# Four dense dot products joined behind the last key scores, and low parts and U splits placed elsewhere, in a transformer layer with an expert table

### What does this kernel compute?

```python
def peer_ffn(h, lp):
    q = (h @ lp['peer_wq']).reshape(b, t, PEER_HEADS, PEER_DQ)
    s1 = jnp.einsum('bthd,hkd->bthk', q[..., :half], keys[0])
    s2 = jnp.einsum('bthd,hkd->bthk', q[..., half:], keys[1])
    v1, i1 = lax.top_k(s1, PEER_TOPK)
    v2, i2 = lax.top_k(s2, PEER_TOPK)
    ...
    top_s, pos = lax.top_k(cand, PEER_TOPK)
    gates = jax.nn.softmax(top_s, axis=-1)
    ...
        act = jnp.einsum('td,ted->te', xb, u_tab[eb])
        act = jax.nn.gelu(act, approximate=False) * gb
        return jnp.einsum('te,ted->td', act, v_tab[eb])
```

### What was edited?

The dense dot products of all four U blocks of step 0 are issued directly behind the last key scores, ahead of the transposes of the chosen pairs and of the gate loop, which becomes one loop. Blocks 0 and 1 of step 0 get places of their own, over the residual tile that has been stored by then, so their loads wait for that store and not for the last query; their high parts are placed ahead of the last head's queries in ScalarE's queue. Block 0 of step 1 is split by GpSimd ahead of the gate copies and not behind them, and its high part stands ahead of the last head's exponentials. All four GELUs stand ahead of the gate loop. The transposed pairs go to other banks (2 to 4). At the end of the first block GpSimd's first low parts wait for the last attention norm and not for the last attention sums, and the waits for three stores move from ScalarE's end of the block to SyncE's start of the next.

```diff
-                    act.wait_ge(ml_stored, 16 * H + 1)
-                    act.wait_ge(at_stored, 16 * H + 1)
-                    act.wait_ge(s_astore, 16 * H + 1)
...
-                    pool.wait_ge(dve_pn, 4 * H)
+                    pool.wait_ge(dve_an, H)
                     pool.sem_inc(s_passed)
                     for u in range(LOW_EARLY):
                         mix_low(pool, u)
...
+        FR = over("FR", "x1", [P, GROUP, KT, P])
+        FL = over("FL", "x1", [P, GROUP, KT, P], f32r)
+        FH = over("FH", "x1", [P, GROUP, KT, P], f32r, skip=4 * GROUP * KT * P)
+
+        def u_place(m, j):
+
+            return (FR, FL, FH) if isinstance(m, int) and m == 0 and j < GROUP else (UR, UL, UH)
...
+                    sp.wait_ge(ml_stored, 16 * H + 1)
+                    sp.wait_ge(at_stored, 16 * H + 1)
                     mix_rows(sp, 1, H - 1, H)
...
+                    sp.wait_ge(s_astore, 16 * H + 1)
                     sp.dma_start(rowR[0:4 * REST, :], rows).then_inc(s_ld3, 16)
...
+                    sp.wait_ge(s_spill, 16 * LT)
+                    u_block(sp, 0, 0); u_block(sp, 0, 1)
                     sp.wait_ge(s_qpe, 2 * PH)
                     sp.wait_ge(s_xl, 1)
-                    u_block(sp, 0, 0); u_block(sp, 0, 1)
-                    def u_next(j):
-                        sp.wait_ge(s_pa, j + 1)
-                        u_block(sp, (j + 2) // SUPER, (j + 2) % SUPER)
-
-                    u_next(0); u_next(1)
+                    for j in range(GROUP):
+                        sp.wait_ge(s_uh, j + 1)
+                        u_block(sp, 0, GROUP + j)
+                    for j in range(2):
+                        sp.wait_ge(s_pa, GROUP + j + 1)
+                        u_block(sp, 1, j)
...
-                    dense_dots(pe, 0, 0); dense_dots(pe, 0, 1)
+                    for j in range(SUPER):
+                        dense_dots(pe, 0, j)
                     pe.wait_ge(s_pairs, 1)
...
-                    with pe.Fori(0, 2) as r:
-                        gate_tokens(r)
-                    dense_dots(pe, 0, 2)
-                    with pe.Fori(2, 4) as r:
-                        gate_tokens(r)
-                    dense_dots(pe, 0, 3)
-                    with pe.Fori(4, GROUNDS) as r:
+                    with pe.Fori(0, GROUNDS) as r:
                         gate_tokens(r)
...
                     for j in range(SUPER):
                         u_low(pool, 0, j)
+                    u_low(pool, 1, 0)
                     for c in range(GCHUNKS):
...
-                    u_low(pool, 1, 0)
...
-                    with act.Fori(3, PH) as m:
+                    with act.Fori(3, PH - 1) as m:
                         keep_queries(m); gate_exps(m - 1); keep_scores(m)
                     u_high(act, 0, 0); u_high(act, 0, 1)
+                    keep_queries(PH - 1); gate_exps(PH - 2); keep_scores(PH - 1)
+                    u_high(act, 0, 2); u_high(act, 0, 3); u_high(act, 1, 0)
                     gate_exps(PH - 1)
-                    u_high(act, 0, 2)
-                    dense_gelu(act, 0, 0); dense_gelu(act, 0, 1)
-                    u_high(act, 0, 3)
+                    for j in range(SUPER):
+                        dense_gelu(act, 0, j)
...
-                    u_high(act, 1, 0)
                     for j in range(8):
                         if j + 2 < 8:
                             weigh(GROUNDS - 1, j + 2)
-                        if j == 7:
+                        if j == 6:
                             act.wait_ge(s_xm, 16 * 3 * XSLOTS)
-                            v_high(act, 0, 0)
+                        if j >= 6:
+                            v_high(act, 0, j - 6)
                         keep_tokens(GROUNDS - 1, j)
-                    v_high(act, 0, 1)
-                    dense_gelu(act, 0, 2); dense_gelu(act, 0, 3)
```

More of the change, by code:

```diff
@@ L1272, in program @@
         s_pa, s_ge = sem("dense_dots"), sem("dense_gelu")
+        FR = over("FR", "x1", [P, GROUP, KT, P])
[3 more added lines that the diff above has]
+            return (FR, FL, FH) if isinstance(m, int) and m == 0 and j < GROUP else (UR, UL, UH)
         def u_block(sp, m, j):
-            sp.dma_start(UR[:, j % 2, :, :], peer_ut[SUPER * m + j]).then_inc(s_ut[j % 2], 16)
+            raw, low, high = u_place(m, j)
+            sp.dma_start(raw[:, j % 2, :, :], peer_ut[SUPER * m + j]).then_inc(s_ut[j % 2], 16)
         def u_high(act, m, j):
+            raw, low, high = u_place(m, j)
             act.wait_ge(s_ut[j % 2], 16 * (2 * m + j // 2) + 16)
-            act.activation(UH[:, j % 2, :, :], UR[:, j % 2, :, :], ACT.Copy).then_inc(s_uh, 1)
+            act.activation(high[:, j % 2, :, :], raw[:, j % 2, :, :], ACT.Copy).then_inc(s_uh, 1)
         def u_low(eng, m, j):
+            raw, low, high = u_place(m, j)
             eng.wait_ge(s_uh, SUPER * m + j + 1)
-            eng.tensor_tensor(UL[:, j % 2, :, :], UR[:, j % 2, :, :], UH[:, j % 2, :, :].bitcast(f32), ALU.subtract).then_inc(s_ul, 1)
+            eng.tensor_tensor(low[:, j % 2, :, :], raw[:, j % 2, :, :], high[:, j % 2, :, :].bitcast(f32), ALU.subtract).then_inc(s_ul, 1)
         VR = over("VR", "ring_place", [P, SLOTS, GROUP, CHUNK], skip=8 * GROUP * D)
@@ L1307, in dense_dots @@
             dst = PS[:, DBANK[j], 0:DTOK]
+            raw, low, high = u_place(m, j)
             for k in range(KT):
-                pe.matmul(dst, UH[:, j % 2, k, :], xh[:, k, :], start=(k == 0), stop=False)
-                pe.matmul(dst, UH[:, j % 2, k, :], xl[:, k, :], start=False, stop=False)
-                last = pe.matmul(dst, UL[:, j % 2, k, :], xh[:, k, :], start=False, stop=(k == KT - 1))
+                pe.matmul(dst, high[:, j % 2, k, :], xh[:, k, :], start=(k == 0), stop=False)
+                pe.matmul(dst, high[:, j % 2, k, :], xl[:, k, :], start=False, stop=False)
+                last = pe.matmul(dst, low[:, j % 2, k, :], xh[:, k, :], start=False, stop=(k == KT - 1))
             last.then_inc(s_pa, 1)
@@ L1430, in chunk_out @@
                                      GS[:, s, :, :].rearrange("p (n b) t -> p n (b t)", b=SUPER)).then_inc(s_gst[s], 16)
[L1432 to L1438, removed]
+                    with sp.Fori(0, GROUNDS) as r:
+                        for s in range(2):
+                            chunk_out(r, s)
                 @block.tensor
@@ L1514, in _ @@
                         for t in range(DT):
-                            last = pe.transpose(PS[:, 5 + q, t * P:(t + 1) * P], pairs[:, t, q, :], ident)
+                            last = pe.transpose(PS[:, 2 + q, t * P:(t + 1) * P], pairs[:, t, q, :], ident)
                     last.then_inc(s_prpe, 1)
                     pe.wait_ge(s_prev, 1)
-                    with pe.Fori(0, 2) as r:
-                        gate_tokens(r)
-                    dense_dots(pe, 0, 2)
-                    with pe.Fori(2, 4) as r:
-                        gate_tokens(r)
-                    dense_dots(pe, 0, 3)
-                    with pe.Fori(4, GROUNDS) as r:
+                    with pe.Fori(0, GROUNDS) as r:
                         gate_tokens(r)
@@ L1610, in _ @@
                     act.activation(g2c[:], cols[:, 3 * KT:4 * KT], ACT.Copy)
-                    with act.Fori(3, PH) as m:
+                    with act.Fori(3, PH - 1) as m:
                         keep_queries(m); gate_exps(m - 1); keep_scores(m)
                     u_high(act, 0, 0); u_high(act, 0, 1)
+                    keep_queries(PH - 1); gate_exps(PH - 2); keep_scores(PH - 1)
+                    u_high(act, 0, 2); u_high(act, 0, 3); u_high(act, 1, 0)
                     gate_exps(PH - 1)
-                    u_high(act, 0, 2)
-                    dense_gelu(act, 0, 0); dense_gelu(act, 0, 1)
-                    u_high(act, 0, 3)
+                    for j in range(SUPER):
+                        dense_gelu(act, 0, j)
                     act.wait_ge(s_prpe, 1)
-                    act.activation(pairT[:, 0:2, :], PS[:, 5:7, 0:DTOK], ACT.Copy, scale=KSCALE)
-                    act.activation(pairT[:, 2, :], PS[:, 7, 0:DTOK], ACT.Copy).then_inc(s_prev, 1)
+                    act.activation(pairT[:, 0:2, :], PS[:, 2:4, 0:DTOK], ACT.Copy, scale=KSCALE)
+                    act.activation(pairT[:, 2, :], PS[:, 4, 0:DTOK], ACT.Copy).then_inc(s_prev, 1)
                     act.wait_ge(s_spill, 16 * LT)
```

### What did one profiled run look like?

How to read it: one execution, slowest core, us unless ns; L and a number is a source line. 1 busy time by engine, 2 the same in 40 slices (tenths; PEclk the granted TensorE clock), 3 DMA queues, 4 the chain that set the end, 5 groups by cost and what they waited for, 6 DMA issues and landing times.

```text
span 3725.5 us, 58886 instructions
## 1 busy us (share of the span) xinstructions
PE 3526.4 (95%) x20872; PEld 3100.7 (83%) x20872; DVE 2829.4 (76%) x3747; ACT 1174.0 (32%) x1917; POOL 1175.4 (32%) x1002
## 2 busy tenths in 40 slices
PE   7999999999996999987899999999999999999997
PEld 3687888888885774446799999999999999999996
DVE  2555665665667114989799999999999999999998
ACT  1222322321322212118633333333333333333331
POOL 1344444444442533101222222222222222222230
PEclk9999999999998998999999999999999999999998
DMA  9433333333333522215899999999999999999996
GB/s 387 150 125 121 121 119 129 119 121 124 119 126 139 194 99 102 79 68 170 282 368 376 364 382 370 365 377 368 376 369 366 375 366 380 371 365 373 375 370 245
DMA packets 229404, 949.47 MB, mean 255 GB/s; under 512 B 21882, under 2 KB 63450, under 8 KB 153954
## 3 DMA queue, kind: packets, MB, share of 16 engines
q1 hardware_dynamic: 171730, 541.85, 40.0%
q0 software_dynamic: 55296, 402.68, 27.7%
q10 hardware_dynamic: 2320, 4.23, 0.3%
HBM read 913.93 MB, written 33.62 MB: 254 GB/s over the span
## 4 chain that ended last, share of the span: by engine, by line
DVE 19%; DVEq 19%; issue 7%; ACT 4%; PE 2%; DMA 0%; ACTq 0%; SPq 0%
DVEq L2125 17%; DVE Ub L2123 7%; DVE acc_r L2134 3%; ACT UH L1279 3%; DVE UL L1283 3%; DVE VL L1303 2%; DVE acc_x L2134 1%; DVE GB L2082 1%; DVEq L2102 1%; ACT AHa L2024 1%; ACT coef L2032 0%; ACT coef L2030 0%; DVE AL L2086 0%; DMA VR<-peer_vt 0%; PE PS L1964 0%
## 5 line engine op out<-in xcount | busy, mean ns | idle before, releaser
L1965 PE MATMUL PS<-AL,VH 128*128 128x320 f32 x2048 | 642.6, 314 | 0.0
L1309 PE MATMUL PS<-xh,UH 128*128 128x320 f32 x2048 | 633.5, 309 | 9.6 <-POOL UL L1283 9.6
L1310 PE MATMUL PS<-xl,UH 128*128 128x320 f32 x2048 | 633.8, 309 | 0.0
L1311 PE MATMUL PS<-xh,UL 128*128 128x320 f32 x2048 | 633.6, 309 | 0.0
L1917 POOL DMA_INDIRECT Vb<-peer_v,stage x192 | 239.1, 1245 | 779.9 <-DVE acc_r L2134 516.2
L395 PE MATMUL PS<-hH,WH 128*128 128x512 f32 (+1 forms) x1312 | 480.5, 366 | 3.1 <-POOL WL L847 2.0
L396 PE MATMUL PS<-hL,WH 128*128 128x512 f32 (+1 forms) x1312 | 462.2, 352 | 0.0
L397 PE MATMUL PS<-hH,WL 128*128 128x512 f32 (+1 forms) x1312 | 461.9, 352 | 0.0
L1964 PE MATMUL PS<-AHa,VH 128*128 128x320 f32 x1024 | 326.6, 319 | 72.4 <-DVE AL L2086 55.7
L1917 POOL DMA_INDIRECT Ub<-peer_u,stage x192 | 218.8, 1139 | 557.5 <-DVE Ub L2123 511.7
L1309 PEld LDWEIGHTS PS<-xh,UH 128*128 128x128 f32 x2048 | 385.4, 188 | 9.8 <-issue 9.8
(11 more groups left out here) (341 smaller groups left out, 7176.6 us busy)
## 6 DMA issues: line engine op xcount, KB each, us to landing
UR<-peer_ut SPq DMA_DIRECT2D x128, 1024.0 KB
VR<-peer_vt SPq DMA_DIRECT2D x256, 512.0 KB
AW<-wada SPq DMA_DIRECT2D x128, 512.0 KB, 3.5
WR<-wseq SPq DMA_DIRECT2D x224, 256.0 KB, 2.6
wr<-wmod SPq DMA_DIRECT2D x32, 1024.0 KB, 10.5
gates_dram<-GS SPq DMA_DIRECT2D x10, 2048.0 KB, 8.9
GB<-gates_dram SPq DMA_DIRECT2D x31, 640.0 KB
oR<-wout SPq DMA_DIRECT2D x32, 512.0 KB, 3.3
```

The costliest lines, as they stand in the source:

```text
L1309: pe.matmul(dst, UH[:, j % 2, k, :], xh[:, k, :], start=(k == 0), stop=False)
L1310: pe.matmul(dst, UH[:, j % 2, k, :], xl[:, k, :], start=False, stop=False)
L1311: last = pe.matmul(dst, UL[:, j % 2, k, :], xh[:, k, :], start=False, stop=(k == KT - 1))
L1965: pe.matmul(low, VH[:, slot, j, cols], AL[:, :, b, :], start=False, stop=False)
```

### What were the times without the change?

| what | value |
|---|---|
| time, median of 3 (lowest, highest) | 3721.85 us (3716.68, 3725.02) |
| profiled execution, its own time | 3727.28 us |
| its span | 3725.5 us |
| TensorE busy | 3526.4 us (95%) |
| VectorE busy | 2829.4 us (76%) |
| ScalarE busy | 1174.0 us (32%) |
| GpSimd busy | 1175.4 us (32%) |
| mean DMA rate over the span | 255 GB/s |

### What happened to the run time?

The kernel needs nearly the same time, 0.18% less.

The changed kernel takes 3716.43 us (median of 20 runs, 3713.39 to 3724.89) where the kernel before takes 3723.39 us (20 runs beside them): a ratio of 0.9982, 95% interval 0.9975 to 0.9989, or 4.1 to 9.3 us saved. The two profiled executions have spans of 3725.5 and 3718.3 us.

The account below looks back on a forecast made before the run. The prediction took different engines to bound the four places touched, with GpSimd's splits stretching short VectorE instructions through the shared port. Its terms, 2.5 + 8 + 2.8 + 2.5 - 2 = 13.8 us saved, gave 3708 us, range 3699 to 3717.

Parts of the forecast that it names:

- End of the mixer: End of the first block: with GpSimd's splits held until the norm is done, VectorE's chain ends about 4 us earlier; 2.5 us booked.
- Gate loop and VectorE's first mark of chosen keys ahead of it: Two 14.69 us gaps between GpSimd's copies return to 10.64, saving 8 us; the first mark no longer meets a split, 2.8 us.
- Splits that meet VectorE's choice of experts: Choice before the last: the first two U splits stall its tensor additions by up to one 4.5 us split; 2 us lost.
- the way to a slower kernel: Last two choices: five splits stall 4.5 us each and delayed block (1,0) holds ScalarE's exponentials, 22 us, 3730 us; slower 0.05.
- End of the gate loop's block: After the gate loop: the last V low part falls from 5.02 to 1.2 us; 2.5 of 4 us booked.
- Room in TensorE's queue for four dot products beside the last choice: Behind the last key scores: the moved dot products should fit while TensorE idles during VectorE's last choice; nothing booked.

### Why was the prediction wrong: the right direction, twice the size?

Forecast was 3708 us, 13.8 us less than the 3721.85 us then measured; the change saved 7.0 us by the medians (3723.39 to 3716.43). The measured time lies just inside the range of 3699 to 3717 us, but the saving is half of the forecast, and with 0.18% it fell where the prediction had put a chance of 0.18 (within 0.2%), not where it had put 0.77. The main cause of the difference: joining the four dense dot products won 10.55 us in the gate loop, but 7.87 us were lost ahead of the loop and 0.77 us behind it. Ahead of it GpSimd's splits of U blocks into low parts now meet two-input instructions of VectorE's choice of experts; behind it the gathers of the expert loop (GpSimd's loads of single table rows) now collide with the last gate store, for which VectorE and SyncE wait.

- End of the mixer, booked at 2.5 us: right. With GpSimd's splits held back, VectorE's scale of 4 elements fell from 2.14 to 0.17 us and the norm from 2.82 to 0.69, and the stretch from the last copy of attention sums to the next block from 16.79 to 13.83 us. With these edits alone undone in the changed kernel it took 15.96 us, so they are worth 2.1 to 3.0 us.
- Gate loop and VectorE's first mark of chosen keys ahead of it, booked at 8 and 2.8 us, 10.8 in all: right. The stretch from ScalarE's copy of the chosen pairs to GpSimd's last gate copy fell from 123.14 to 112.59 us, 10.55 us.
- Splits that meet VectorE's choice of experts, booked at 2 us lost: this is the step that failed. The prediction put it as a stall of up to one 4.5 us split in the choice before the last, then halved it. In the choice before the last a pair of small additions took 5.83 us instead of 0.65, since two splits followed each other, and an instruction at its end 1.34 instead of 0.23, beside a later split. In the last choice the split of U block 0 of step 1 held an instruction of 0.23 us for 4.38 us, while a stall of 2.57 us there was gone. That is 7.9 us together (5.2 + 1.1 + 4.15 - 2.57), and the stretch from the last query to the copy of the pairs grew from 34.82 to 42.69 us. With GpSimd's first two splits left out (zeros as those low parts) the changed kernel took 3706.26 us, and its trace was 5.7 us shorter from the last query to the end of the expert loop's first step; for the later splits the cause is read from their ends in the trace, and no run leaves them out. The mechanism was foreseen and the size was not: the prediction named five splits that stall VectorE for 4.5 us each as the way to a slower kernel, but in its sum booked half of one stall, and nothing for the last choice.
- End of the gate loop's block, booked at 2.5 us gained: this step failed too. VectorE did start the expert loop 4.93 us sooner after the last gate copy (2.01 us behind it instead of 6.94). The prediction saw that VectorE and SyncE next wait for the last gate store, but took that store's length as given. It took 19.9 us, since the gathers now start 2.6 us after the last gate copy and run beside it, and VectorE waited 13.7 us. From the last gate copy to the end of the first step 58.67 us became 59.44. With the gathers held until the store had landed, the store took 10.1 us and the wait fell to 3.9 us. With VectorE's and SyncE's waits moved to the first instruction that needs the store, the kernel took 3712.05 us and that stretch 53.83 us (1803.50 to 1857.33), 4.84 less than before the change: the gain was there, behind the waits.
- Room in TensorE's queue for four dot products beside the last choice, nothing booked: right. TensorE waited 10.5 us for the choice behind them.

The terms measured add up to 2.96 + 10.55 - 7.87 - 0.77 = 4.9 us. Another 2.1 us of the two traces' difference lie ahead of the last copy of attention sums (1200.91 and 1198.81), where the change does nothing. The traces of the changed kernel with the gathers held, the waits moved or two splits left out, whose code is the same up to there, reach that copy at 1192.64, 1194.86 and 1196.73 us, so 2.1 us is within the spread of single executions. The saving of 7.0 us has an interval of 4.1 to 9.3 us, which holds 4.9; that the remaining 2 us are nothing but spread is not shown.

### What carries over to other kernels?

When work is moved to fill an idle engine, price its helpers too: for every GpSimd instruction that reads SBUF (the on-chip memory that both engines work in), look which VectorE instruction will stand beside it. Where it has two inputs, as a bound book the whole GpSimd instruction, and do so for every such meeting: here there were three, and one was booked, at half. One input is no safe sign by itself: the scale of 4 elements, whose row names one tile, took 2.14 us beside a split and 0.17 without, while MAX8 kept its 0.88 us. When a block ends sooner, ask what the next block starts at once and which transfer still in flight it will slow, and put the wait for that transfer at the first instruction that needs it.

### What did the runs show of the hardware?

A store of some 4,100 small packets on SyncE's queue took 19.9 us beside four gathers on GpSimd's queue, and 10.1 us with the gathers held back; the nine gate stores before it have a median of 8.9 us. Store and gathers are 6.35 MB together, over 19.9 us a rate of 319 GB/s; so by estimate the store ended about when the bytes of both had moved. The Trainium skill's page "DMA: Bandwidth & Descriptors", section "Queues, rings and completion order", says that each DMA engine takes turns between its queues, packet by packet. By that rule a queue of small packets loses most beside one of large packets, if the page's packets are those that the profile counts, which no run here shows; the traces show the longer store, with 4,127 packets for 2.16 MB beside 576 for 4.19 MB, and not the order of turns.

A pair of VectorE additions beside two GpSimd splits that followed each other took 5.83 us instead of 0.65: the first addition 1.23 us, to the end of the first split, the second 4.67 us, to the end of the second. So each of two instructions behind each other can lose to a split of its own.
